# One short matmul of 64 columns in the first units of each 256-column part

## The edit

`short` issues one matmul of 64 columns with a 128x128 weight tile, both cut from the tokens' own tiles, into `sp[0][:, 1, 0:64]`, a bank which nobody reads at that point. It is called once after the first unit of a_out, b_out and w_o; once after the third unit of an up part, and once after the second unit of a down part, where the part streams 256 columns (two mlps and the last ffn). That makes nine calls. In every up part the units 2 and 3 are moved from the loop into straight code, and the loop has one turn less.

```diff
+SHORT = 64
...
+            def short(tiles):
+
+                pe.matmul(sp[0][:, 1, 0:SHORT], tiles[:, 0:P], tiles[:, 0:SHORT], start=True, stop=True)
...
                 unit(0)
                 begin(g)
                 unit(1)
+                if T == SEQ:
+                    short(HH)
                 with pe.Fori(0, KD // 2 - 1) as i:
...
                 wide(g, 1, T0, T, between=norm_sum)
-                with pe.Fori(0, g.units // 2 - 1) as i:
-                    for j in range(2, 4):
+                for j in range(2, 4):
+                    wide(g, j, T0, T)
+                    if j == 2 and T == SEQ:
+                        short(XH[:, 0])
+                with pe.Fori(0, g.units // 2 - 2) as i:
+                    for j in range(4, 6):
                         wide(g, j, T0, T, it=i, per=2)
...
                 wide(g, j, META, SEQ, oT_waits() if j == 0 else None, high=OH, low=OL)
+                if j == 0:
+                    short(OH[:, 0])
             mlp(0)
...
                 wide(g, j, META, SEQ, oT_waits() if j == 0 else None, high=OH, low=OL)
+                if j == 0:
+                    short(OH[:, 0])
             mlp(1)
...
                 wide(g, j, META, SEQ, oT_waits() if j == 0 else None)
+                if j == 0:
+                    short(XH[:, 0])
```

## The computation

```python
def squared_relu_mlp(h, w_up, w_down):      # mlp, twice, 1024 -> 4096 -> 1024
    a = jax.nn.relu(h @ w_up)
    return (a * a) @ w_down

def swiglu(h, w1, w3, w2):                  # ffn, four times, 1024 -> 2816 -> 1024
    return (jax.nn.silu(h @ w1) * (h @ w3)) @ w2

x = x + o @ w_out                           # end of each attention
...
h = h + rmsnorm(o @ w_o, g)
```

## Baseline

| | us |
|---|---|
| median of 3 executions | 1688.59 (1679.3 to 1691.89) |
| the profiled execution's own time | 1696.02 |
| its span | 1694.2 |
| TensorE matmul (PE) busy | 1636.9 (97%) |
| TensorE weight load (PEld) busy | 1549.9 (91%) |
| VectorE (DVE) busy | 1038.4 (61%) |
| ScalarE (ACT) busy | 757.4 (45%) |
| share of PE in the chain that ended last | 85% |

### One profiled run, no edit

The page is one execution under the profiler, slowest core; times in us unless marked ns, Lnnn a source line. Parts: engine busy times, 40 slices in busy tenths (PEclk is TensorE's granted clock), DMA queues, the critical chain, the costliest instruction groups (busy, mean ns, idle before and its releaser), DMA issues.

```text
span 1694.2 us, 31126 instructions
## 1 busy us (share of the span) xinstructions
PE 1636.9 (97%) x12728; PEld 1549.9 (91%) x12728; DVE 1038.4 (61%) x1256; ACT 757.4 (45%) x1007; POOL 6.4 (0%) x21
## 2 busy tenths in 40 slices
PE   7989999998899999999999999999999999999999
PEld 5868999987799998999987999989999897789998
DVE  7786665558766555666557666466664657576653
ACT  3335554432645434444445444444443435554443
POOL 0000000000000000000000000000000000000000
PEclk9999999999999999999999999999999999999999
DMA  6602566643146666456731656635576352145673
GB/s 168 171 26 62 179 182 183 190 121 91 61 133 190 178 195 195 150 175 192 194 109 52 189 180 183 190 100 174 177 204 164 121 178 75 39 137 175 197 205 93
DMA packets 347107, 253.01 MB, mean 149 GB/s; under 512 B 32622, under 2 KB 345868, under 8 KB 347036
## 3 DMA queue, kind: packets, MB, share of 16 engines
q1 hardware_dynamic: 345424, 250.00, 50.2%
q10 hardware_dynamic: 1612, 2.02, 0.4%
HBM read 250.95 MB, written 1.05 MB: 149 GB/s over the span
## 4 chain that ended last, share of the span: by engine, by line
PE 85%; DVE 9%; ACT 3%; DMA 1%; issue 1%; ACTq 0%; DVEq 0%; SPq 0%
PE acc L497 25%; PE acc L498 25%; PE acc L499 25%; DVE w_low L1425 2%; PE acc L694 2%; PE spare L672 2%; PE acc L522 1%; ACT w_high L1019 1%; PE acc L680 1%; DMA w_raw<-in_ffn_w_dram 1%; PE spare L522 1%; DVE xg_low L1469 1%; DVE x_state L1632 1%; DVE evac_a L1630 1%; PE spare L554 1%
## 5 line engine op out<-in xcount | busy, mean ns | idle before, releaser
L1425 DVE TENSOR_TENSOR w_low<-w_raw,w_high 128x2048 fp32r<-128x2048 f32 (+3 forms) x226 | 533.8, 2362 | 389.2 <-ACT w_high L1019 389.1
L1019 ACT ACTIVATE w_high<-w_raw 128x2048 fp32r<-128x2048 f32 (+3 forms) x226 | 445.5, 1971 | 672.1 <-PE acc L499 633.2
L497 PE MATMUL acc<-xg_high,w_high 128*128 128x272 f32 (+3 forms) x2416 | 698.3, 289 | 13.7 <-DVE xg_low L1469 10.2
L498 PE MATMUL acc<-xg_low,w_high 128*128 128x272 f32 (+3 forms) x2416 | 686.9, 284 | 0.0
L499 PE MATMUL acc<-xg_high,w_low 128*128 128x272 f32 (+3 forms) x2416 | 686.8, 284 | 0.0
L497 PEld LDWEIGHTS acc<-xg_high,w_high 128*128 128x128 f32 (+2 forms) x2416 | 456.0, 189 | 26.5 <-issue 14.0
L498 PEld LDWEIGHTS acc<-xg_low,w_high 128*128 128x128 f32 (+2 forms) x2416 | 452.6, 187 | 4.3 <-issue 3.3
L499 PEld LDWEIGHTS acc<-xg_high,w_low 128*128 128x128 f32 (+2 forms) x2416 | 452.7, 187 | 0.2
L497 PE MATMUL acc<-hidden_high,w_high 128*128 128x256 f32 (+1 forms) x1216 | 343.9, 283 | 1.6 <-DVE w_low L1425 1.5
L499 PE MATMUL acc<-hidden_high,w_low 128*128 128x256 f32 (+1 forms) x1216 | 343.3, 282 | 0.0
L498 PE MATMUL acc<-hidden_low,w_high 128*128 128x256 f32 (+1 forms) x1216 | 343.3, 282 | 0.0
(11 more groups left out here) (244 smaller groups left out, 1342.5 us busy)
## 6 DMA issues: line engine op xcount, KB each, us to landing
w_raw<-in_ffn_w_dram SPq DMA_DIRECT2D x88, 1024.0 KB, 5.3
w_raw<-in_ffn_w_dram SPq DMA_DIRECT2D x32, 1408.0 KB, 7.1
w_raw<-in_mlp_w_up_dram SPq DMA_DIRECT2D x32, 1024.0 KB, 5.5
w_raw<-in_mlp_w_down_dram SPq DMA_DIRECT2D x32, 1024.0 KB, 5.7
w_raw<-in_attn_w_qkv_dram SPq DMA_DIRECT2D x12, 1024.0 KB, 5.1
w_raw<-in_a_w_in_dram SPq DMA_DIRECT2D x18, 256.0 KB, 4.3
w_raw<-in_a_w_in_dram SPq DMA_DIRECT2D x4, 1024.0 KB, 7.8
w_raw<-in_a_w_out_dram SPq DMA_DIRECT2D x4, 1024.0 KB, 5.3
```

Source lines behind the costliest of these rows:

```text
L497: pe.matmul(dst, high_w, high, start=first, stop=False)
L498: pe.matmul(dst, high_w, low, start=False, stop=False)
L1019: act.activation(whi[slot(c)][:, 0:SIZES[c]], raw[c % 2][:, 0:SIZES[c]], ACT.Copy).then_inc(S["w_high"], 1)
L1425: dve.tensor_tensor(wlo[slot(c)][:, s], raw[c % 2][:, s], whi[slot(c)][:, s].bitcast(F32), ALU.subtract)\
```

## A guess before measuring

The prediction took TensorE's matmul stream at full granted clock as the bound. Two thirds of at most 18.6 us, 12.5 us, less 2 us for the short matmuls gave about 10.5 us: 1678 us, range 1665 to 1692 us.

## Measured

About level: a run takes 0.33% less time than it did.

The kernel with the change took 1684.14 us (median of 22, 1681.63 to 1688.98); the kernel before, timed beside it, took 1689.59 us (median of 22, 1679.3 to 1696.78). The ratio is 0.9967, with a 95% interval of 0.9954 to 0.9981: 5.5 us less, 3.2 to 7.8. The profiled execution took 1684.01 us, and its span is 1682.2 us, 12.0 us under the span of the profile before. That is twice the difference of the medians, and the experiments explain why.

A forecast was written before the change was run, and what follows sets the result against it.

The forecast's parts named there:

- That the stream has two paces, and that a short matmul sets the faster one: First mlp's up part: 113.3 or 117.8 ns a step, kept once set; no effect of the short matmul: one in three.
- The bound of 18.6 us: Mlps, last ffn and three output parts: 4,140 matmuls behind the short ones, each 4.5 ns faster, at most.
- Two thirds of the bound: Over all those parts, 12.5 us would come; already fast stretches give nothing, and late weights may set the slower pace.
- 2 us were forecast: Cost of the nine short matmuls together, each at its neighbours' pace plus a refill like 0.22 us.
- the forecast of 10.5: Whole kernel: net gain of about 10.5 us, from 12.5 us less 2 us.
- The output parts: a_out, b_out and w_o: 432 matmuls counted in the bound at 4.5 ns each.
- Late weights: 1 MB chunks land in 5.5 us against 5.44 us for a unit, so may stop the stream and set the slower pace.
- The other side: The short matmul sets the slower pace also in stretches that had drawn the faster one; time about 1706 us.

## Looking back

### Why the prediction was right in direction and twice too large

**That the stream has two paces, and that a short matmul sets the faster one: right.** In the kernel with the change, and in those with its short matmuls in the last ffn alone or in the mlps alone, every long part that had one (up and down parts of the two mlps and of the last ffn) ran at 113 ns a step, from one matmul's start to the next, behind it, 12 of 12, and five of them had run at 118 ns just before it. With 256 columns in place of 64, all six parts ran at 118 ns and the kernel took 1700.28 us, against 1690.11 us for the kernel before in the same session. So the length of the extra matmul decides, and the main cause of the 5.5 us gained is that the 64-column matmul takes away the 118 ns pace that the long parts otherwise draw in some executions. The spread shows it too: 22 executions of the kernel before lie within 17.5 us, 22 with the change within 7.4 us. The clock is not the cause: the granted share was 0.9936 in the mean with the change and 0.9943 in 29 executions of the kernel before.

**The bound of 18.6 us: nearly right, as what lies between the two ends.** The prediction took all 4,140 steps behind the nine short matmuls at 4.5 ns each. The kernel with the long parts all forced to 118 ns took 1700.28 us, and the change, with all at 113 ns, took 1684.14 us: 16.1 us apart. The six parts have 3,708 steps of 4.45 ns behind their short matmul, 16.5 us.

**"Two thirds of the bound", 12.5 us, is to come: this step failed.** The prediction allowed for stretches that already ran at the faster pace, but no row sized them: what it showed was the first mlp of one profile, where both parts ran at 118 ns. In that profile five of six long parts did. Its execution took 1696.02 us, 7.4 us over the median from which the gain was then subtracted; the profile's own time beside the median was the warning. Two further profiles of the unchanged kernel, at 1688.95 and 1679.91 us, had three and five of six parts at 113 ns, against one in the first. The steps at 118 ns were 3,132, 1,932 and 396, in the mean 1,820 of 3,708, so by these three draws the typical execution already had half of the gain. What was left is 1,820 x 4.45 ns = 8.1 us in place of 12.5. From it go about 1.3 us for the nine short matmuls, where 2 us were forecast. The 1.3 us come from a kernel in which the first mlp's up part has seven of them in place of one: it took 91.15 us in place of 90.04, and 0.2 us of that is a unit at 118 ns ahead of the first, so 0.15 us each. That leaves 6.8 us, inside the measured 3.2 to 7.8 us.

That the two profiled spans lie 12.0 us apart, near the forecast of 10.5, is luck: the first profile had drawn nearly all parts at 118 ns, and in three openings of later parts a lower clock, 1.4 to 1.5 us each, that the profile after the change does not have there.

**The output parts: two thirds of their share can't be had.** Their 432 steps were in the sum. In a_out and b_out the pace was 118 ns on both sides of the short matmul in each of the four cases seen, so 288 steps, 1.3 us, can't be had this way; without one, too, these two parts ran at 118 ns in every trace. In w_o both cases ran at 113 ns behind it, one of them turned from 118. Why the streams from the attention's output don't turn was not tried.

**The straight code: taken as free, and alone it is not.** The change also moves units 2 and 3 of every up part out of the loop. With units 2 and 3 ahead of the loop and no short matmul the kernel took 1695.89 us, 0.32% more than before (0.10 to 0.53). With the short matmuls and without the straight code it took 1687.4 us; 21 short matmuls more at 0.15 us are 3.2 us of that, which leaves 1684.2 us, the time of the change. So the straight code costs next to nothing once the short matmuls are there, give or take the 2.6 us of that run's interval. That it alone draws 118 ns more often fits, but isn't shown: 4 of 12 long parts without a short matmul ran at 113 ns in straight code, 9 of 18 in the kernel before. A lower clock may have added to it: the granted share was 0.9932 in the mean of its 12 executions, against 0.9943.

**Late weights: none in the loops, one wait outside them.** The fear was that 1 MB chunks, landing in 5.5 us, would stop a stream whose unit of 48 matmuls takes 5.44 us. They land in 5.6 us after the change, and the units of the loops of the long parts follow one another without a stop. But ahead of the last down part, whose chunks of 1408 KB land in 6.9 us, TensorE waits longer after the change for `w_low`, the low part of the weights. The first line is from the kernel before, the second from the kernel with the change:

```profile
1623.41 0.36 PE L497 MATMUL acc<-hidden_high,w_high 128*128 128x256 f32 x1 [0.35 <-DVE w_low L1425]
1612.85 0.36 PE L498 MATMUL acc<-hidden_high,w_high 128*128 128x256 f32 x1 [1.18 <-DVE w_low L1442]
```

This wait was 0.73 to 1.18 us in the four traces whose last up part ran at 113 ns, and at most 0.51 us in the other five: the faster stream comes earlier, its next weights do not. So a few tenths of a microsecond of the gain are lost there, a term that the sum did not have.

**The other side,** a short matmul that sets the slower pace at about 1706 us, did not come. The 256-column matmul shows that an extra matmul can do so, at 1700.28 us; for 1706 us the prediction gave no working.

### What to carry to other kernels

Set the profiled execution's own time beside the median before subtracting a gain that was read in it: where a kernel's executions spread by 1%, one profile shows one draw. Where a stream of equal weight loads and matmuls holds for hundreds of microseconds, compare the distance between starts over its stretches; 4% can hang on how the stream was entered, and one odd matmul may set it for the rest of the part. Try the odd matmul's length: here 64 columns gained and 256 columns were worse than none.

### What the runs showed of the hardware that was not expected

A stream of 128x128 weight loads and 256-column fp32r matmuls, at the granted clock of 2.4 GHz, has two steady paces, 113.3 and 117.8 ns, and keeps either for over 100 us, through loop turns. In the first, each weight load starts 110 ns ahead of its own matmul; in the second, 114 to 115 ns. A stop can lead to either: behind the wait for `w_low` ahead of the first mlp's third unit, about 0.64 us from start to start in both, the kernel before ran at 117.8 ns in the first profile and at 113.3 ns in the second. One inserted matmul of 64 columns led to the first pace in all six long parts, one of 256 columns to the second; the two streams that read the attention's output stayed at 117.8 ns behind either. What in TensorE holds the two apart stays open. The 272-column stream ran at 123 ns a step behind its second unit in all nine traces.

That loads run under the matmul ahead of them is seen in the kernel before, on TensorE's weight loads (start us, length us): the load for the matmul that starts at 180.21 us starts at 180.10, with the matmul ahead.

```profile
180.10 0.19 PEld L499 LDWEIGHTS acc<-xg_high,w_low 128*128 128x128 f32 x1
```

The Trainium skill, on the page "TensorE: Matmul & The Clock Gate", in "Back-to-back issue gap", says that in a stream of load and matmul pairs the spacing is set by both. The traces fit that, since the same matmul has two spacings here, with its load at two distances. The section's formula for the gap of an isolated matmul, columns divided by 2.4 plus 2.5 ns, would make an estimated 109.2 ns for 256 columns. The stream here took 113.3 or 117.8 ns, and the measurement decides.

The lower clock is a second draw of the executions. In the kernel before, the opening of the second ffn's up part has a granted clock of 0.88 in the first profile, and after the change it has 1.00 (us, PE busy (count), granted clock, DMA share, GB/s; all of PE). Before:

```profile
908.00:922.00 14.00, 11.53 (x51) 0.88 0.01 2
```

After:

```profile
905.00:919.00 14.00, 11.52 (x63) 1.00 0.00 1
```

In that opening TensorE waits for its inputs between groups of six or more matmuls. Before, the granted clock from 916 to 919 us is 0.50, the level of 1.2 GHz. With that stretch the part took 136.72 us, without it 135.30 us. In two of the three profiles of the kernel before it did not come there, so it is no effect of the change.
